# Turning the input of each stage by transposing transfers instead of TensorE products with the identity

### What is the reference?

```python
def reference(x, ...):
    x = _layernorm(x, ln_in_g, ln_in_b)
    for l in range(2):
        h = einsum('bsd,dc->bsc', x, w_in[l]) + b_in[l]
        q, k, v, g_a, u_b, v_b, g_b, r_a, r_b = _split_cols(h)
        y_a = _swa_sinks(q, k, v, sinks[l]) * silu(g_a)          # window 128, 8 heads of 64, 2 kv heads
        y_b = _chunked_sgu(gelu(u_b), gelu(v_b), vn_g[l], vn_b[l], w_s[l], b_s[l]) * silu(g_b)
        merged = (sigmoid(r_a) * einsum('bsc,cd->bsd', y_a, p_a[l])
                  + sigmoid(r_b) * einsum('bsc,cd->bsd', y_b, p_b[l]))
        out = einsum('bsd,de->bse', merged, w_out[l]) + b_out[l]
        x = _layernorm(ALPHA * x + out, ln_g[l], ln_b[l])
    return x
```

### What does the change do?

SyncE issues four transposing transfers for each stage, one for each 128 tokens, from `xbf` straight into `xT`. VectorE then multiplies by the gain and adds the bias in `xT`, in place, in eight operations of 128 x 512. TensorE's products with the identity and ScalarE's eight copies from PSUM are gone. `xbf` comes free when the transfer has landed.

```diff
-        def turn_x(s, kc2):                      # TensorE
-            b, freed = banks.take("X", ("t", s, kc2), x_ev(s, 2 * kc2 + 1))
-            if freed:
-                w.wait_ge(*freed)
-            for h in range(2):
-                kc = 2 * kc2 + h
-                for j in range(4):
-                    w.wait_ge(*xb_ev(s, j))
-                    i = e.transpose(out=psX[:, h * 512 + j * 128:h * 512 + (j + 1) * 128],
-                                    in_=xbf[:, j, kc * 128:(kc + 1) * 128], identity=ident[:])
-            i.then_inc(t_mm.sem)
...
-        def x_out(s, kc2):                       # ScalarE
-            gi, xT = 2 * stages[s][1], xT2[s % 2]
-            w.wait_ge(*t_mm(s, kc2))
-            for h in range(2):
-                kc = 2 * kc2 + h
-                e.activation(out=xT[:, kc, :], in_=psX[:, h * 512:(h + 1) * 512], func=AF.Identity,
-                             bias=gT(gi + 1, kc), scale=gT(gi, kc)).then_inc(x_ev.sem)
...
+    def in_gain_at(s, here):
+
+        if s == NS - 1:
+            return ()
+        if s in PAIRS:
+            return range(8) if here == ("u", 3) else ()
+        part, first = ("pb", 0) if s in (1, 3) else ("ga", 0)
+        return (2 * here[1], 2 * here[1] + 1) if here[0] == part and here[1] < 4 else ()
+
+    def turned(s, j):
+
+        return d_xt[j], 16 * (s + 1)
...
+        def in_gain(s, kc):                      # VectorE
+
+            for j in range(4):
+                w.wait_ge(*turned(s, j))
+            gi, x = 2 * stages[s][1], xT2[s % 2][:, kc, :]
+            e.tensor_scalar(out=x, in0=x, scalar1=gT(gi, kc), scalar2=gT(gi + 1, kc), op0=ALU.mult,
+                            op1=ALU.add).then_inc(x_ev.sem)
...
+        def turn_x(s, j):                        # SyncE
+
+            w.wait_ge(*xb_ev(s, j))
+            if s > 1:
+                w.wait_ge(*r_mm(s - 2, 15))
+            e.dma_start_transpose(out=xT2[s % 2][:, :, j * 128:(j + 1) * 128], in_=xbf[:, j, :]).then_inc(d_xt[j], 16)
+
+        def turn_at(s, here):
+
+            if s == NS - 1:
+                return []
+            if s == 0:
+                at = (("vb", 2), ("vb", 3), ("u", 0), ("u", 0))
+            elif s % 4 in (1, 2):
+                at = (("out", 3), ("out", 3), late(s)[1], late(s)[3])
+            else:
+                at = (("out", 3), ("out", 3), x_late(s)[1], x_late(s)[2])
+            return [j for j in range(4) if at[j] == here]
```

More of the change, by code:

```diff
@@ L64 @@
 class Banks:
-    POOLS = {"A": (0, 1, 2), "S": (3, 4, 5), "G": (5, 6, 7), "W": (0, 1, 2, 3, 4), "X": (5,), "O": (6,), "T": (7,)}
+    POOLS = {"A": (0, 1, 2), "S": (3, 4, 5), "G": (5, 6, 7), "W": (0, 1, 2, 3, 4), "O": (6,), "T": (7,)}
     def __init__(self):
@@ L222, in build @@
     ps = [es.enter_context(nc.psum_tensor("ps%d" % i, [128, 512], F32)) for i in range(8)]
-    psX = ps[5][:].bitcast(BF16)
     psP = ps[7][:].bitcast(BF16)
@@ L263, in build @@
     pb_mm, pa_mm, o_mm = event("pb_mm", 8), event("pa_mm", 8), event("o_mm", 8)
-    t_mm, sg_mm, sc_mm = event("t_mm", 4), event("sg_mm", 4), event("sc_mm", 16)
+    sg_mm, sc_mm = event("sg_mm", 4), event("sc_mm", 16)
     tu_mm, pv_mm, cc_mm = event("tu_mm", 4), event("pv_mm", 4), event("cc_mm")
     q_ev, k_ev, vb_ev, u_ev = event("q_ev", 4), event("k_ev", 2), event("vb_ev", 4), event("u_ev", 4)
-    gb_ev, ga_ev, r_ev, x_ev = event("gb_ev", 4), event("ga_ev", 4), event("r_ev", 16), event("x_ev", 8)
+    gb_ev, ga_ev, r_ev = event("gb_ev", 4), event("ga_ev", 4), event("r_ev", 16)
     p_ev, ek_ev = event("p_ev", 32), event("ek_ev", 4)
     xb_ev, sec_ev, app_ev, fin_ev = event("xb_ev", 4), event("sec_ev", 4), event("app_ev", 4), event("fin_ev")
+    x_ev = event("x_ev", 8)
     z_ev, nbp_ev, nbi_ev = event("z_ev", 8), event("nbp_ev", 2), event("nbi_ev", 2)
@@ L292, in build @@
     d_stg = [sem("d_stg%d" % i) for i in range(2)]
+    d_xt = [sem("d_xt%d" % j) for j in range(4)]
     d_cs, d_sk, d_vbc, d_vbb = sem("d_cs"), sem("d_sk"), sem("d_vbc"), sem("d_vbb")
@@ L417, in residual_in @@
         return rh_ev(stages[s][0] - 2, 2 * j + 1)
-    def turn_at(s, here):
+    def in_gain_at(s, here):
+        if s == NS - 1:
+            return ()
         if s in PAIRS:
[L422 to L425, removed]
+            return range(8) if here == ("u", 3) else ()
[3 more added lines that the diff above has]
+        return d_xt[j], 16 * (s + 1)
     def tensor(e):
@@ L585, in extra @@
         def extra(s, here):
-            for s1, kc2 in turn_at(s, here):
-                if here[0] == "u":
-                    turn_x(s1, kc2)
             if s == 0 and here == ("u", 1):
@@ L596, in tensor @@
         w.wait_ge(msk_ev.sem, MSK_IDENT)
-        for kc2 in range(4):
-            turn_x(0, kc2)
-        w.wait_ge(set_ev.sem, SET_ALL)
         q_part(0)
@@ L624, in tensor @@
                     attn(s, 16 + m // 2)
-                else:
-                    for s1, kc2 in turn_at(s, ("pb", m)):
-                        turn_x(s1, kc2)
             if s + 1 < NS:
@@ L647, in x_apply @@
             w.wait_ge(*rsi_ev(s, j // 2))
+            if s > 0:
+                w.wait_ge(*turned(s - 1, j))
             norm(xbf[:, j, :], xres[:, s, j, :], smi[s], j).then_inc(xb_ev.sem)
@@ L662, in to_bf @@
                 w.wait_ge(*rsp_ev(s, j // 2))
+                w.wait_ge(*turned(s + 1, j))
                 if s == 0:
@@ L724, in extra @@
                         x_apply(1, j)
-            for s1, kc2 in turn_at(s, here):
-                x_out(s1, kc2)
             x_at = x_late(s)
@@ L759, in scalar @@
         w.wait_ge(d_cs, 16)
-        for kc2 in range(4):
-            x_out(0, kc2)
         w.wait_ge(set_ev.sem, SET_ALL)
@@ L1015, in extra @@
         def extra(s, here):
+            for kc in in_gain_at(s, here):
+                in_gain(s + 1, kc)
             if s == 0:
@@ L1075, in vector @@
                             scalar2=None, op0=ALU.mult).then_inc(set_ev.sem)
+        for kc in range(8):
+            in_gain(0, kc)
         w.wait_ge(vo.sem, vo.n)
@@ L1411, in x_again @@
             e.dma_start(out=xres[:, t % 2, j, :], in_=x_d[r0:r0 + 128, :]).then_inc(d_xr[t % 2][j], 16)
+        def turn_x(s, j):
[13 more added lines that the diff above has]
+            return [j for j in range(4) if at[j] == here]
         def extra(s, here):
+            for j in turn_at(s, here):
+                turn_x(s + 1, j)
             if s == 0 and here == ("2vb", 0):
@@ L1417, in extra @@
                 out_bias(0)
-                w.wait_ge(*t_mm(1, 3))
+                for j in range(4):
+                    w.wait_ge(*turned(1, j))
                 scratch(1)
@@ L1452, in sync @@
             e.dma_start(out=mixed[0:1, l, :], in_=vbb_d[l:l + 1, :]).then_inc(d_vbb, 16)
+        for j in range(4):
+            turn_x(0, j)
         w.wait_ge(*landed(1))
@@ L1460, in sync @@
                 keep(s - 1, S_WO + 1)
+                extra(s, ("out", 3))
                 load(("out", s - 1))
```

### Where does the old version spend its time?

One profiled execution on the slowest core, in us unless ns is written; L12 is line 12 of the kernel. 1 busy time (PEld: TensorE's weight loads), 2 busy tenths in 40 slices (PEclk: granted clock), 3 DMA queues, 4 the chain that ended last, 5 costly groups with the idle time before them and its releaser, 6 DMA issues.

```text
span 3509.8 us, 61606 instructions; the slowest of 8 cores (3497.8 to 3509.8 us)
## 1 busy us (share of the span) xinstructions
PE 3405.4 (97%) x18320; PEld 1595.6 (45%) x18320; DVE 2433.0 (69%) x5217; ACT 1758.2 (50%) x4003; POOL 1093.0 (31%) x1050
## 2 busy tenths in 40 slices
PE   5999999999999999999999999999999999999997
PEld 2444444444444444444444444444444444444443
DVE  3576767766777677776667766776766777667677
ACT  4555454554445654445544545544455444555443
POOL 1243242223331333322333313233323333132343
PEclk9999999999999999999999999999999999999999
DMA  9868853544534445543465344553445534455342
GB/s 181 195 185 169 235 193 129 179 147 168 198 139 163 143 165 197 164 149 138 154 202 185 130 148 151 193 186 138 151 147 178 192 139 154 147 175 192 139 144 103
DMA packets 97092, 577.75 MB, mean 165 GB/s; under 512 B 11010, under 2 KB 11266, under 8 KB 41348
## 3 DMA queue, kind: packets, MB, share of 16 engines
q1 hardware_dynamic: 92020, 545.04, 45.0%
q0 software_dynamic: 4032, 28.31, 5.3%
q10 hardware_dynamic: 720, 0.46, 0.1%
HBM read 540.22 MB, written 61.87 MB: 172 GB/s over the span
## 4 chain that ended last, share of the span: by engine, by line
PE 77%; DVE 8%; issue 6%; ACT 4%; POOL 4%; DMA 1%; DVEq 0%; ACTq 0%; SPq 0%; POOLq 0%
PE ps L440 40%; PE ps L582 11%; PE ps L494 10%; PE ps L508 5%; PE ps L533 3%; PE ps L451 2%; PE ps L556 2%; PE ps L480 2%; POOL xres L1213 1%; PE ps L544 1%; DVE gbT L923 1%; POOL xres L1215 1%; DVE tRa L987 1%; DMA xbf<-bs 1%; ACT Pq L709 1%
## 5 line engine op out<-in xcount | busy, mean ns | idle before, releaser
L440 PE MATMUL ps<-xT,ring 128*128 128x512 bf16 x8016 | 1854.5, 380 | 10.3 <-DVE tRa L987 4.4
L440 PEld LDWEIGHTS ps<-xT,ring 128*128 128x128 bf16 x8016 | 775.1, 98 | 929.1 <-issue 53.4
L1257 POOL TENSOR_TENSOR Pq<-Pq,rcp 128x512 bf16<-128x512 bf16 x256 | 261.3, 1041 | 1384.4 <-DVE rcp L967 1384.4
L709 ACT ACTIVATE Pq<-ps,nmx 128x128 bf16<-128x128 f32 x1024 | 372.8, 376 | 315.5 <-DVE nmx L941 314.5
L494 PE MATMUL ps<-ring,tRb 128*128 128x512 bf16 x2016 | 441.8, 379 | 2.1 <-DVE tRb L990 1.9
L1215 POOL TENSOR_TENSOR xres<-xres,gb 128x512 f32<-128x512 f32 x264 | 340.0, 1288 | 38.1 <-POOL xres L1213 0.4
L1213 POOL TENSOR_TENSOR xres<-xres,gb 128x512 f32<-128x512 f32 x264 | 343.7, 1302 | 0.0
L494 PEld LDWEIGHTS ps<-ring,tRb 128*128 128x128 bf16 x2016 | 195.4, 98 | 234.1 <-issue 8.9
L642 ACT ACTIVATE xres<-xres,sm_p 128x1024 f32<-128x1024 f32 (+1 forms) x129 | 155.5, 1218 | 247.2 <-DVE sm_p L847 214.4
L582 PE MATMUL ps<-gbT,ring 128*128 128x512 bf16 x1024 | 257.9, 381 | 0.0
L938 DVE TENSOR_REDUCE nmx<-ps 128x2 f32<-128x256 f32 x512 | 217.6, 425 | 53.2 <-DVE ps L934 0.5
(11 more groups left out here) (132 smaller groups left out, 3991.9 us busy)
## 6 DMA issues: line engine op xcount, KB each, us to landing
ring<-ws SPq DMA_DIRECT2D x376, 1024.0 KB, 5.3
xres<-x SPq DMA_DIRECT2D x64, 512.0 KB, 8.3
y<-xres SPq DMA_DIRECT2D x60, 512.0 KB, 7.5
stg<-x SPq DMA_DIRECT2D x56, 512.0 KB, 6.3
ring<-wpk POOLq DMA_DIRECT2D x18, 1024.0 KB, 17.6
ws<-ring SPq DMA_DIRECT2D x18, 1024.0 KB, 14.9
ring<-ws SPq DMA_DIRECT2D x29, 512.0 KB, 3.6
gb<-wpk POOLq DMA_DIRECT2D x3, 1024.0 KB, 12.4
```

The lines of the kernel that those rows point to most:

```text
L440: i = e.matmul(ps[b][:], sl[:, kc, col * 128:(col + 1) * 128], xT[:, kc, :], start=kc == 0, stop=kc == 7)
L709: e.activation(out=Pq[:, q, hk * 4 + c, :], in_=o[:, hk, 1, :], func=AF.Exp, scale=0.125, bias=nmx[:, q, i:i + 1], accum_out=den[:, q, i:i ...
L1257: e.tensor_tensor(out=p, in0=p, in1=r.unsqueeze(2).to_broadcast([128, 4, 128]), op=ALU.mult).then_inc(pn_ev.sem)
```

### How fast was the old version?

| | before |
|---|---|
| time, median of 3 runs | 3512.87 us (3508.03 to 3518.69) |
| the profiled execution: its own time; span of its slowest core | 3511.34 us; 3509.8 us |
| TensorE (PE) busy, share of the span | 3405.4 us, 97% |
| VectorE (DVE) busy | 2433.0 us, 69% |
| ScalarE (ACT) busy | 1758.2 us, 50% |
| GpSimd (POOL) busy | 1093.0 us, 31% |
| moved by DMA | 577.75 MB, 165 GB/s |

### Faster or slower?

Run time went up by 3.0%.

The kernel became slower: 3616.80 us (median of 5 runs) against 3509.73 us for the kernel before on the same chip, a ratio of 1.0304 with a 95% interval of 1.0274 to 1.0333. The forecast was 3457 us. In some executions the cores of one die show a lower granted clock and the time is longer: ratios, and times given one by one or as a range, leave these out, while the medians of the changed kernels hold them and would be 1 to 4 us lower without them.

The account below looks back on a forecast made before the run. The prediction took TensorE, busy 97% of the span, to bound the kernel. It summed 3513 us - 63 (turning gone) + 5 (start) + 2 (VectorE) = 3457 us, with a range of 3440 to 3550 us.

Parts of the forecast that it names:

- the forecast had 7 us: Costs added in the sum: 5 us lost at the start and 2 us for new waits of TensorE on VectorE.
- the 63 us taken off TensorE: Turning on TensorE's path, 2.03 us a steady stage with nothing in parallel, taken out of 31 stages.
- about 2.03 us a stage: In a steady stage, four groups of eight turning products take 0.45 + 0.56 + 0.57 + 0.45 us of the chain.
- the transfers would land in time: Last transfer, issued around the end of the u part, lands about when ga begins, even at 7 us.
- the plain rate of slab loads: A slab of 1024 KB lands in 5.3 us, so a turned 256 KB block would take 1.3 us.
- a DMA share of 0.52 in a middle stage: In the stretch of the middle projections the DMA engines were at 0.52, cited for transfers landing in time.
- the allowance of 5 us for the start: At the start, where DMA is crowded and the first input waits for the transfers, 5 us lost.
- VectorE has room for eight operations, at 2 us in the sum: From stage 4 on in the ga part; they fit beside VectorE's 15.61 of 27.60 us busy; 2 us added.
- the 4 us allowed: Upper bound for VectorE's eight operations a stage, from 505 ns for a two-input bf16 operation of the same shape.
- the 2 us held likelier: VectorE's eight operations a stage nearer 2 us than 4 us, since these have one tensor input.
- a few us: Over the whole kernel, no new wait of TensorE on VectorE worth more than this in all.
- The way to a slower end that the prediction named: Transposing transfers of 12 us each delay slabs; VectorE stands at ga, 4 us a stage, about 3580 us; slower 0.26.

### Why was the prediction wrong?

The main cause of the measured outcome is that the new way of the layer input costs some 155 us, where the forecast had 7 us, and so more than the 63 us taken off TensorE. Its three parts are of like size, and three edits, each on top of the last, gave them back one by one:

- 53 us: the early inputs come late, in transfers of small pieces through full DMA engines. With TensorE turning the inputs 1 and 3 again and nothing else changed back, the time fell from 3616.80 to 3563.86 us.
- 59 us: VectorE's eight operations for gain and bias in each stage (the work on 512 tokens in one layer) make TensorE wait. With them left out for the inputs from 4 on as well, it fell to 3504.51 us.
- 41 to 46 us: the transfers hold SyncE's loads of x for the residual back. With all four transfers of the stages 5, 9, ... 29 issued behind these loads as well, it fell to 3458.92 and 3463.37 us.

In time, 61 of the 100 us between the two profiled spans arose up to the end of stage 2 on the slowest core, where TensorE stood three times, 31 to 41 us each, for a turned input; another 52 us arose in the stages 5, 9, ... 29, 7.4 us each. Step by step:

- That TensorE's turning stood on the path and was worth about 2.03 us a stage was right. With VectorE's operations left out and the transfers behind the loads of x, the mean stretches of the four kinds of stages from 4 on were 2.0 to 2.5 us shorter than before. From stage 3 to the end 68 us were won, where 28 turnings make 57 us; 5.8 us of the surplus arose in stage 3. That kernel has no gain and bias there on any engine, so these figures are not the price of the turning alone.
- That the transfers would land in time was argued from the plain rate of slab loads and a DMA share of 0.52 in a middle stage. The transfers did land 4.8 us after issue in the median. The first step that failed is the allowance of 5 us for the start: it took the crowding for a matter of one short wait. In the two long waits of stages 0 and 2 the DMA share was 1.03 and 1.11, one transfer held SyncE 25 us and another 31 us in its issue, and the loss was 61 us on the slowest core. The page before showed the crowding: the DMA engines are at 9, 8, 6, 8 and 8 tenths in its first five slices of 88 us, and at 3 to 5 tenths in nearly all others. It lists slab stores at 14.9 us from issue to landing where slab loads take 5.3 us, and in its trace a load of 256 KB in that stretch took 26.8 us.
- The transposing mode was the lesser part of it: with plain copies of the same blocks in the same places the kernel took 3587 to 3593 us, 26 us less; nearly all of it in the input of stage 3 (23 us of the stretch of stage 2 on the slowest core, though five of the eight cores took 150.1 to 157.7 us there, near the 150.7 to 155.0 us of plain copies). The rest goes to crowding by weight casts and slab stores, or to the pieces of 256 bytes that both kinds of copy have: in the kernel before, with the engines as full, no issue held SyncE over 2.54 us. The crowding was read from the queues' shares; no run took the casts away or made the pieces larger.
- That VectorE has room for eight operations, at 2 us in the sum, is the second step that failed. Their length was not the fault: they took 0.405 us in the median, 3.2 us a stage, within the 4 us allowed though above the 2 us held likelier. Priced was the share of busy time in the middle stretch, 15.61 of 27.60 us. But in the ga part the operations stand ahead of the attention scores, and TensorE's wait for ScalarE's exponentials rose from 15.5 to 45.6 us; with the operations left out it was 15.0 us. Their price was 59 us where "a few us" were forecast. No run kept them and changed their place alone.
- SyncE's order was no term of the sum, and this is the third. SyncE works through its program in order: a transfer that waits for the normalised rows, or is slow to issue, holds the stores of y and the loads of x behind it. SyncE's waits for these rows rose from 125.8 to 592.0 us, and VectorE's for x from 0.8 to 40.9 us. With the order changed and VectorE's operations out, the seven stages took 6.6 us less each.
- The way to a slower end that the prediction named was transfers of 12 us in all stages, late slabs, and a wait of 4 us in each. The transfers were not slow in all stages, and TensorE waited for a slab once, for 1.7 us. The side was seen; its mechanism was another.

The three prices are those of edits made in this order, and need not hold in another. Moving VectorE's operations to the pb part in the seven stages, with two of the four transfers behind the loads of x, made the kernel 17 us slower (3581.12 against 3563.86 us, TensorE turning the inputs 1 and 3 in both). What of the 6.6 us would be won by the order with the operations kept was not measured.

### What carries over to other kernels?

Work that moves from an engine to a transfer is priced where the queues are fullest, at the start above all, and not in a typical stage; the one stretch where weights are cast may cost about as much as all others gain (61 us against 63 us here). When a transfer that waits for a result is put into a queue, ask what stands behind it there: the loads that come late are another stage's wait. Room on an engine is a matter of what the added operations stand ahead of, so follow the next operation that TensorE waits for rather than the busy share.

### What was not expected of the hardware?

- A transposing transfer of 256 KB held the issuing engine for 31.3 us while the DMA share was 1.11, and 1.25 us in the median; a plain copy in pieces of 256 bytes held it for 21.6 us at most and 0.60 us in the median. Stores of slabs near such transfers are held too: the two just ahead of the first one were issued in 3.7 and 3.9 us, and one behind two plain copies took 16.3 us. In the kernel before, with the DMA engines as full, no issue took over 2.54 us.
- A turned block does not land later than a plain copy of the same pieces in the median (4.8 us against 5.3 us). The Trainium skill ("Advanced Engine Details and Errata", section "X-Bar Transpose (TRN2)") states that transposing transfers on this chip are as fast as regular ones; the medians agree. In the crowded stage 2 they were not on the slowest cores: 39.3 us over before with transposing, 16.2 us with plain copies.
- One wait of VectorE costs TensorE's clock as well. In stage 13 of the kernel after, VectorE stood 6.05 us for x; these are the stretch in which TensorE then runs out of work and the one after it (granted clock 0.81 and 0.83, and 1.00 in all of that stage before):

```profile
1571.00:1580.00 9.00, 5.06 (x21) 2.08 (x19) 8.79 (x19) 0.69 (x1) 0.00 (x0) 0.81 1.04 421
1580.00:1590.00 10.00, 7.31 (x28) 2.80 (x27) 6.46 (x18) 6.33 (x21) 0.00 (x0) 0.83 0.12 50
```
